# A layer with a product-key expert mixer: which engine makes the one-hot groups, which half rows come first, and how the forget gate's logits are multiplied

**Profile.** One profiled execution on the slowest core, in us unless ns is written; L12 is line 12 of the kernel. 1 busy time (PEld: TensorE's weight loads), 2 busy tenths in 40 slices (PEclk: granted clock), 3 DMA queues, 4 the chain that ended last, 5 costly groups with the idle time before them and its releaser, 6 DMA issues.

```text
span 2113.1 us, 20611 instructions
## 1 busy us (share of the span) xinstructions
PE 1738.2 (82%) x7557; PEld 1404.9 (66%) x7557; DVE 1475.2 (70%) x2011; ACT 773.1 (37%) x1410; POOL 731.8 (35%) x528
## 2 busy tenths in 40 slices
PE   6999999999999997998888843342435999999991
PEld 5888877888888886887877743332324666666660
DVE  5556354554566645589999989998797566666668
ACT  5444445556554545200332228895751000000000
POOL 0000000000000000055666687777475444444455
PEclk9999999999999999999999975555555999999995
DMA  7555434645656554399999999999697999999999
GB/s 252 192 187 179 142 138 155 226 167 199 199 206 210 182 190 161 109 409 404 380 421 421 420 421 422 421 405 423 264 413 243 410 409 409 409 409 409 409 405 347
DMA packets 183637, 643.24 MB, mean 304 GB/s; under 512 B 21091, under 2 KB 21747, under 8 KB 149875
## 3 DMA queue, kind: packets, MB, share of 16 engines
q0 software_dynamic: 74944, 408.45, 47.8%
q1 hardware_dynamic: 108418, 233.42, 30.8%
q10 hardware_dynamic: 176, 0.07, 0.0%
HBM read 639.80 MB, written 2.10 MB: 304 GB/s over the span
## 4 chain that ended last, share of the span: by engine, by line
PE 43%; DMA 23%; DVE 19%; POOL 6%; ACT 5%; issue 3%; DVEq 0%; ACTq 0%; POOLq 0%
PE ps L1434 35%; DMA late<-in_peer_v,rope 19%; DVE late L1306 9%; POOL late L441 6%; DMA late<-in_peer_u,mask 3%; PE ps L1654 3%; DVE resid L1389 3%; ACT att L853 1%; PE ps L1716 1%; PE ps L1693 1%; PE ps L1469 1%; ACT stage L853 1%; DMA late<-in_peer_u,expert_idx 1%; DVE stage L1356 1%; ACT att L860 1%
## 5 line engine op out<-in xcount | busy, mean ns | idle before, releaser
L1434 PE MATMUL ps<-weight_parts,rowsT_parts 128*128 128x512 f32 x3264 | 757.4, 392 | 1.4 <-DVE rowsT_parts L1169 1.4
L1434 PEld LDWEIGHTS ps<-weight_parts,rowsT_parts 128*128 128x128 f32 x3264 | 612.3, 189 | 129.7 <-issue 1.8
L909 DVE TENSOR_TENSOR weight_parts<-weight_ring,weight_parts 128x1024 fp32r<-128x1024 f32 x272 | 331.1, 1224 | 335.9 <-ACT weight_parts L489 334.4
L1740 PE MATMUL ps<-normed,late 128*128 128x512 f32 x1024 | 442.0, 595 | 0.7 <-ACT late L828 0.7
L489 ACT ACTIVATE weight_parts<-weight_ring 128x1024 fp32r<-128x1024 f32 x272 | 286.9, 1060 | 370.0 <-PE ps L1434 369.5
L1740 PEld LDWEIGHTS ps<-normed,late 128*128 128x128 f32 x1024 | 302.5, 296 | 139.7 <-issue 2.7
L1306 DVE CUSTOM_DVE_ANT_0 late<-late,normed 128x2048 f32<-128x2048 f32 x159 | 357.5, 2287 | 9.6 <-DMA late<-in_peer_u,expert_idx 4.4
L441 POOL DMA_INDIRECT late<-in_peer_v,rope x256 | 260.9, 1019 | 263.3 <-DVE resid L1389 240.3
L441 POOL DMA_INDIRECT late<-in_peer_u,expert_idx x128 | 212.6, 1661 | 228.7 <-DVEq L1246 105.0
L441 POOL DMA_INDIRECT late<-in_peer_u,mask x128 | 250.9, 1960 | 92.8 <-DVE tri L1306 51.5
L1389 DVE SCALAR_TENSOR_TENSOR resid<-late,tri,resid 128x1024 f32<-128x1024 f32 x128 | 164.4, 1284 | 89.2 <-DMA late<-in_peer_v,rope 89.2
(11 more groups left out here) (238 smaller groups left out, 1282.5 us busy)
## 6 DMA issues: line engine op xcount, KB each, us to landing
weight_ring<-in_w_in SPq DMA_DIRECT2D x88, 1024.0 KB, 4.9
normed<-in_peer_v SPq DMA_DIRECT2D x128, 512.0 KB, 6.8
weight_ring<-in_w_out SPq DMA_DIRECT2D x16, 1024.0 KB, 5.1
weight_ring<-in_w_peer_q SPq DMA_DIRECT2D x13, 1024.0 KB, 5.7
weight_ring<-in_w_mkv SPq DMA_DIRECT2D x8, 1024.0 KB, 4.9
weight_ring<-in_w_fox_up SPq DMA_DIRECT2D x8, 1024.0 KB, 5.0
weight_ring<-in_w_ret_up SPq DMA_DIRECT2D x8, 1024.0 KB, 5.0
weight_ring<-in_w_mq SPq DMA_DIRECT2D x4, 1024.0 KB, 5.3
```

What stands on the lines that cost most here:

```text
L909: V.tensor_tensor(ws[:, 1, n % NRING], raw[:, n // 2 % NRING, n % 2 * KU:(n % 2 + 1) * KU], ws_hi[:, n % NRING], ALU.subtract).then_inc(lo ...
L1434: ins = T.matmul(ps[:, 2 * par + t, :], hTs[:, rp, k0 + KU * i + kk, t * P:(t + 1) * P], ws[:, wp, n % NRING, kk, :], start=i == 0 and kk ...
L1740: ins = T.matmul(ps[:, 2 * t + b, :], wide0[:, i // 64, :, i % 64] if t == 0 else wide1[:, :, i], vdense[i % NVD][:, b * CW:(b + 1) * CW], ...
```

**Old kernel.**

- median of 3 runs: 2113.23 us (2111.76 to 2118.49)
- profiled execution: 2114.84 us, span 2113.1 us
- PE busy: 1738.2 us, 82%
- DVE busy: 1475.2 us, 70%
- ACT busy: 773.1 us, 37%
- POOL busy: 731.8 us, 35%
- DMA: 643.24 MB, mean 304 GB/s

**Computes.**

```python
proj = h @ w_in                                   # (256, 2048) @ (2048, N_IN); 8 columns of it are ff
log_f = jax.nn.log_sigmoid(ff.astype(jnp.float32) + b_forget.astype(jnp.float32))
cum_logf = jnp.cumsum(log_f.transpose(0, 2, 1), axis=-1)
...
# _peer_block: 128 experts for each token, e_idx and gate from two top-16 lists
act = jnp.einsum('tkd,td->tk', peer_u[ii], hh)
w = gg * jax.nn.gelu(act)
return jnp.einsum('tk,tkd->td', w, peer_v[ii])    # the output adds this to x
```

**Change tried.** It has three parts. In the second tile, groups 32 to 55 go to ScalarE and VectorE in turn (even and odd) instead of three to one, and VectorE's places in its loop move a little. Behind the loop, one half row instead of four is added before the last eight groups and three instead of eight between them; the six buffers of half rows are numbered in another order, so that the first gathers use the space of another row buffer, and only the first 4 half rows instead of 12 have to be of tile 0. The forget gate's logits are made with the 16 or 8 weight columns stationary and 256 tokens moving, during chunk 7; VectorE copies the two parts (high and low weights), and two small products with a 16 x 8 table of ones fold and turn them, during chunk 8.

```diff
--- before.py
+++ after.py
@@ -53,7 +53,7 @@
 
     if q < NWG:
         return q % 4 != 3
-    return q < 2 * NWG - QT // GT and q % 4 != 3
+    return q < 2 * NWG - QT // GT and q % 2 == 0
 
 
 def hot_time(q):
@@ -61,8 +61,8 @@
     if q < NWG:
         return SLOTS + 17 + 15 * (q // 4) // 2
     if q < NWG + 16:
-        return SLOTS + 81 + (q - NWG) * 5 // 4
-    return SLOTS + 108 + (q - NWG - 16) * 9 // 4
+        return SLOTS + 82 + (q - NWG) * 11 // 8
+    return SLOTS + 112 + (q - NWG - 16) * 7 // 4
 
 
 def hots_before(q, act):
@@ -71,7 +71,7 @@
 
 PIECES = {n: p for p, n in enumerate([8, 12, 16, 20, 26, 31, 36, 41, 46] + [51 + 11 * i // 2 for i in range(12)])}
 GATES_AT = {50: 0, 114: 1}
-V_FIRST = 12
+V_FIRST = 4
 V_TILE = [0] * V_FIRST
 for _ in range(TT * SLOTS - V_FIRST):
     V_TILE.append(int((V_TILE.count(1) + 1) * (SLOTS - V_FIRST) <= (V_TILE.count(0) + 1 - V_FIRST) * SLOTS))
@@ -139,7 +139,7 @@
         mask = sb("mask", [P, 384])
         rope = sb("rope", [P, 2, TT, HD // 2])
         iota = sb("iota", [P, P])
-        delta = sb("delta", [40, 8])
+        delta = sb("delta", [40, 16])
         gains = sb("gains", [P, 3, KT])
         hgain = sb("head_gains", [P, 6])
         rgain = sb("ret_gain", [P, RETH])
@@ -202,7 +202,7 @@
         late = sb("late", [P, 38912])
         urows = [late[:, a:a + D] for a in [8192 + D * k for k in range(NG)] + [32768, 34816, 36864]]
         rows1 = [late[:, 36864:38912], hh[:, 0, :], hh[:, 1, :]]
-        vgath = [late[:, 32768 + HALF * k:32768 + HALF * (k + 1)] for k in range(NVG)]
+        vgath = [late[:, 32768 + HALF * k:32768 + HALF * (k + 1)] for k in (4, 5, 0, 1, 2, 3)]
         turned_u = [[late[:, 0:D], late[:, D:2 * D]], [late[:, 36864:38912]] * 2]
         vdense = [hh[:, :, :].rearrange("p t d -> p (t d)")[:, HALF * k:HALF * (k + 1)] for k in range(NVD)]
 
@@ -253,6 +253,7 @@
         hi_ready, lo_ready, raw_used = sem("hi_ready"), sem("lo_ready"), sem("raw_used")
         rows_hi, rows_lo, src_hi, src_lo = sem("rows_hi"), sem("rows_lo"), sem("src_hi"), sem("src_lo")
         wff_hi, wff_lo = sem("wff_hi"), sem("wff_lo")
+        ff_parts, ff_copied = sem("ff_parts"), sem("ff_copied")
         evacuated = [sem("evacuated0"), sem("evacuated1")]
         eps_set, hgain_ready = sem("eps_set"), sem("hgain_ready")
         chunk_ss, ss_summed = sem("chunk_ss"), sem("ss_summed")
@@ -467,7 +468,7 @@
                 if n >= NVG:
                     pool.wait_ge(vgathered, n - NVG + 1)
                 elif n % 2 == 0:
-                    last = max(m for m in range(TT * SLOTS) if ROW_SLOT[m] == NG + n // 2)
+                    last = max(m for m in range(TT * SLOTS) if ROW_SLOT[m] == NG + (n // 2 + 2) % 3)
                     pool.wait_ge(dotted, direct(last + 1))
                 c = V_TILE[n] * SLOTS + V_SLOT[n]
                 gather(vgath[n % NVG], v_halves, half_idx[:, c:c + 1], vg_ready[n % NVG])
@@ -1078,12 +1079,14 @@
                     norm_chunk(c % 2, c, c)
                 elif c < 8:
                     rope_chunk(c)
+                    if c == 7:
+                        dve.wait_ge(ff_parts, 1)
+                        V.tensor_copy(cq[0:16, :], ps[0:16, M + 2, 0:SEQ]).then_inc(ff_copied, 1)
                 elif c == 8:
 
                     dve.wait_ge(ff_done, 1)
-                    ff = ps[:, M + 2, 0:32].rearrange("p (t w h) -> p t w h", w=2, h=8)
-                    st.link(V.tensor_tensor(lx[:, :, :], ff[:, :, 0, :], bf[:, :].unsqueeze(1).to_broadcast([P, TT, 8]), ALU.add))
-                    V.tensor_tensor(lx[:, :, :], ff[:, :, 1, :], lx[:, :, :], ALU.add).then_inc(lf_x, 1)
+                    ff = ps[:, M + 3, 0:16].rearrange("p (t h) -> p t h", h=8)
+                    V.tensor_tensor(lx[:, :, :], ff, bf[:, :].unsqueeze(1).to_broadcast([P, TT, 8]), ALU.add).then_inc(lf_x, 1)
                     dve.wait_ge(lf_e, 1)
                     st.mark(V.scalar_tensor_tensor(lf[:, :, 0:8], lx[:, :, :], 0.0, le[:, :, :], ALU.min, ALU.subtract))
                     st.link(V.scalar_tensor_tensor(lf[:, :, 32:40], lx[:, :, :], 0.0, le[:, :, :], ALU.min, ALU.subtract))
@@ -1093,7 +1096,7 @@
                     dve.wait_ge(cum_done, 1)
                     st.link(V.memset(cq, 1.0))
                     st.mark(V.tensor_copy(cq[0:8, :], ps[0:8, M + 3, 0:SEQ]))
-                    db = delta[:, :].unsqueeze(2).to_broadcast([40, 8, SEQ])
+                    db = delta[:, 0:8].unsqueeze(2).to_broadcast([40, 8, SEQ])
                     st.link(V.scalar_tensor_tensor(rh, db, -1.0, ps[0:40, M + 3, 0:SEQ].unsqueeze(1).to_broadcast([40, 8, SEQ]),
                                                    ALU.mult, ALU.mult))
                     V.tensor_copy(rh[0:8], db[0:8]).then_inc(cum_ready, 1)
@@ -1390,14 +1393,12 @@
                                        ALU.mult, ALU.add).then_inc(vgathered, 1)
 
             dve.wait_ge(weighted, 3)
-            for n in range(2):
-                add_gathered(n)
             weigh(1, 2)
-            for n in range(2, 4):
-                add_gathered(n)
+            add_gathered(0)
             for q in range(2 * NWG - QT // GT, 2 * NWG):
                 make_hot(q)
-                add_gathered(q - 2 * NWG + V_FIRST)
+                if q % 2 and q < 2 * NWG - 1:
+                    add_gathered((q - 2 * NWG + QT // GT) // 2 + 1)
             dve.wait_ge(weighted, 4)
             for n in range(V_FIRST, TT * SLOTS):
                 if n == DENSE_ADDS:
@@ -1477,17 +1478,18 @@
                 units(c, 0, 6)
                 if 1 <= c <= 8:
                     transpose_stage(c - 1)
+                if c == 7:
+                    pe.wait_ge(wff_lo, 1)
+                    for k in range(KT):
+                        for rp in range(2):
+                            n = 8 if rp else 16
+                            ins = T.matmul(ps[0:n, M + 2, 0:SEQ], wffs[:, k, :, :].rearrange("p w n -> p (w n)")[:, 0:n], hTs[:, rp, k, :],
+                                           start=k == 0 and rp == 0, stop=k == KT - 1 and rp == 1, skip_group_check=True)
+                    ins.then_inc(ff_parts, 1)
                 if c == 8:
-                    pe.wait_ge(wff_lo, 1)
-
+                    pe.wait_ge(ff_copied, 1)
                     for t in range(TT):
-                        for k in range(KT):
-                            for rp in range(2):
-                                n = 16 - 8 * rp
-                                ins = T.matmul(ps[:, M + 2, t * 16:t * 16 + n], hTs[:, rp, k, t * P:(t + 1) * P],
-                                               wffs[:, k, :, :].rearrange("p w n -> p (w n)")[:, 0:n],
-                                               start=k == 0 and rp == 0, stop=k == KT - 1 and rp == 1,
-                                               skip_group_check=True)
+                        ins = T.matmul(ps[:, M + 3, t * 8:(t + 1) * 8], cq[0:16, t * P:(t + 1) * P], delta[0:16, 8:16], start=True, stop=True)
                     ins.then_inc(ff_done, 1)
                 if c == 9:
 
@@ -1761,7 +1763,8 @@
     i, j = np.arange(SEQ)[None, :], np.arange(SEQ)[:, None]
     dec = np.exp(lg[:, None, None].astype(np.float64) * np.abs(i - j)) * (j // RET_CHUNK <= i // RET_CHUNK)
     dec = np.concatenate([dec[:, 0:P, :], dec[:, P:SEQ, P:SEQ]], axis=2).astype(f)
-    delta = np.zeros((40, 8), f)
+    delta = np.zeros((40, 16), f)
+    delta[np.arange(16), 8 + np.arange(16) % 8] = 1
     delta[np.arange(8), np.arange(8)] = 1
     delta[32 + np.arange(8), np.arange(8)] = 1
     iota = np.tile(np.arange(P, dtype=f), (P, 1))
```

**Forecast.** VectorE was taken to pace the gathers, about 410 GB/s of transfers to limit the dense stage, and TensorE to have no idle time at the forget logits; 10 + 4 + 4.5, about 18 us, gave 2095 us, range 2086 to 2105.

**After the run.** New time over old: 0.9883, so faster.

The kernel after takes 2090.16 us (median of 4 runs, 2087.95 to 2095.69), the kernel before 2115.17 us (4 runs, 2111.76 to 2118.49): ratio 0.9883, 95% interval 0.9863 to 0.9903, that is 24.7 us (20.5 to 29.0) less. The profiled executions differ by 27.3 us, 2113.1 against 2085.8 us of span.

The account below looks back on a forecast made before the run.

Parts of the forecast that it names:

- groups in turn: Second tile's gathers, rows 208 to 256: ending VectorE's 18.4 us of waits against 9.8 us more work gains 9 to 11 us.
- forget logits: Forget gate's logits: 9.2 us for 64 products become 3.8 us plus folds below 1 us, saving 4 to 5 us.
- half rows: Before the dense stage: dense starts 14 us earlier, eight more half rows cost 10 or 11 us, net 3 us plus 1.
- The rival by which VectorE's added work would pace: Second tile's gathers: VectorE, 95% busy, paces with 9.8 us more; half rows left cost 11 us; 2121 us; slower given 0.02.
- the buffers' order: Before the dense stage: the half rows' earlier buffer gains 1 us more.

**Why the prediction was right, and why its sum was too small.**

The measured outcome, 24.7 us (20.5 to 29.0) less, has three causes, and their gains, each measured alone, add up to 23.5 us: groups in turn 11.4 us (7.0 to 16.1), the forget logits 8.5 us (5.3 to 11.4), the half rows 3.6 us (0.2 to 7.2). The prediction said 18 us and 2095 us, with a range of 2086 to 2105 us; measured were 2090.16 us. Of the 6.7 us that its sum was short, the forget logits account for 4.0 us and the groups for 1.4 us. The rest lies inside the intervals.

**Groups in turn: right.** VectorE makes a share of the one-hot groups inside the loop that frees the gathers' row buffers, and each of its groups needs a buffer that TensorE's product of an earlier group (the spread) sets free. The prediction held that VectorE's four waits, 18.4 us, for spreads that ScalarE was late with paced the gathers, that six groups more cost VectorE 9.8 us, and that 9 to 11 us remain. All four waits vanished, and the 48 last row products and what lies among them took 129.2 instead of 139.6 us. With only the groups put in turn this was 129.6 us. The mechanism is the waiting and not the share of the work: with VectorE's groups only put later, and none given to it, the waits for spreads fell to 9.2 us and the kernel was 6.1 us faster (3.0 to 9.3). The rival by which VectorE's added work would pace, because it was 95% busy already, did not win: VectorE did become busy throughout (128.0 us of the 130 us from 1437 us), but the time it added was less than the waits it ended. The DMA engines' share in this stretch rose from 0.87 to 0.97 as well, so which of the two paces it now is open. The 2121 us given for that rival do not follow from the two costs named with it: 9.8 and 11 us on top of 2113 us are 2134 us, and only with the 14 us of an earlier dense start taken off does it come to 2120 us.

**Half rows: right in kind and, as far as the wide interval tells, in size.** The prediction set 14 us of an earlier dense start against 10 to 11 us for eight more half rows behind it, net 3 us, and 1 us for the buffers' order. The dense products began 14.5 us sooner behind the row products, and 9.4 us came back before the end (11.9 us with this part alone, which was 3.6 us faster, 0.2 to 7.2). The 1 us for the buffers' order was not measured by itself. The reading that made this possible is that in the dense stretch both TensorE (10.00 us busy of 10) and the DMA engines (share 1.02 to 1.03, 410 GB/s) are full: what is not gathered before has to be moved after. A stretch of the kernel after (its length; busy us of PE, PEld, DVE, ACT, POOL; granted clock; DMA share; GB/s):

```profile
1700.00:1710.00 10.00, 10.00 (x25) 6.79 (x24) 6.18 (x6) 0.00 (x0) 4.66 (x5) 1.00 1.03 411
```

**Forget logits: the direction right, the term mis-sized.** The prediction took 4 to 5 us, from the products' own time. Those took 9.39 us and take 4.3 us with the folds, 5.0 us less, so that sum came out. What it missed is TensorE's clock. While 64 products of 16 or 8 moving columns ran, the granted clock fell from 1.00 (2.4 GHz) to 0.50 (1.2 GHz). Even the 5.0 us are therefore only in part the products' own: at the pace that they had before the fall all 64 would take an estimated 7.0 us, so some 2.4 us of the 9.39 us were the clock's. The 96 large products behind them took 24.61 instead of 22.07 us. Behind the first attention logits the clock was at 0.50 once more and cost 3 us, in three of the four profiles with the old logits. Attention began 10.1 us sooner: 5.0 us at the logits, 2.5 and 3.0 us behind them, less some 0.5 us by which the kernel after came later to the logits. With the new logits alone the kernel was 8.5 us faster. With their products run twice (8.1 us with the folds, longer than the 7.0 us above), the clock stayed at 1.00 and attention still began 7.0 us sooner than before. The rows that show it were in the profile of before: a granted clock of 0.50 from 225 to 230 us with TensorE busy for 5.00 of 5.00 us. The profile page's 40 slices hide it, since their clock digit is 9 there. The step that failed was to price an instruction by its own duration alone. The Trainium skill, "TensorE: Matmul & The Clock Gate", section "What's actually happening", says that "the default state is throttled, and activity releases the throttle". The trace agrees in so far as the clock fell while each product moved only 16 or 8 columns, and it shows that a TensorE whose record is busy without a gap can still lose its clock.

What stays open: the old form of the logits loses the clock, and neither the length of the stretch (7.7 us of the new products kept it) nor weights of 128 x 128 alone (the large products load them too) explains that. Whether it is the narrow moving side or the weight loads without a pause (5.00 of 5.00 us) was not tried apart. Nor is it shown that the second fall, around 270 us, comes from the old logits themselves: it stands in the three profiles in which the first attention logits began at 265.86 us or later, and in none of the four in which they began at 264.47 us or earlier, one of which has the old logits. Of the 1.7 us between attention and the parts no cause was looked for, and kernels without any edit there differ by up to 2.3 us in it.

**What to carry to other kernels.**

An engine that makes a share of the work inside the loop that frees buffers should not come to its share before the other engine has done its own: look in the waits for few, long, equal ones (four of 2.9 to 5.2 us here), and turn the shares or move the places until they go. A run of products with a moving side of a few columns cost more here than it lasted: read the granted clock in stretches of 5 us in and behind such a run, and try the few columns as the stationary side. Where the last stage fills the DMA engines, starting it sooner pays only for what is not left over into it.

**What the runs showed of the hardware.**

GpSimd's issue of a half row took 0.94 us with VectorE idle, 1.14 us between VectorE's adds and groups, and once 6.52 or 6.53 us, in all seven kernels. In the kernels before and after, and in the one with the half rows' part alone, VectorE did six adds without a pause at that time. GpSimd in the kernel after (start us, us), and the long issue in the kernel before:

```profile
1583.29 1.14 POOL L442 DMA_INDIRECT late<-in_peer_v,rope  x1 [3.31 <-DVE resid L1392]
1587.74 6.52 POOL L442 DMA_INDIRECT late<-in_peer_v,rope  x1 [3.31 <-DVE resid L1392]
1594.57 0.94 POOL L442 DMA_INDIRECT late<-in_peer_v,rope  x1 [0.30 <-issue]
...
1624.51 6.52 POOL L441 DMA_INDIRECT late<-in_peer_v,rope  x1 [1.68 <-DVE resid L1389]
```

VectorE's last add of the six, which reads two inputs from SBUF, and the next add, in the kernel after:

```profile
1592.16 1.29 DVE L1392 SCALAR_TENSOR_TENSOR resid<-late,tri,resid 128x1024 f32<-128x1024 f32 x1
1600.18 1.29 DVE L1392 SCALAR_TENSOR_TENSOR resid<-late,head_v,resid 128x1024 f32<-128x1024 f32 x1 [6.74 <-DMA late<-in_peer_v,rope]
```

The issue ends at 1594.26 us, 0.8 us behind the end of the adds at 1593.45 us; in the kernel before it ends at 1631.03 us, 0.8 us behind theirs at 1630.22 us. In the 10 us from 1590 us the DMA engines' share was 0.53, and VectorE then waited 6.7 us. An issue among VectorE's long products, which read two inputs from SBUF as well, took 1.9 to 2.2 us and also ended 0.8 us behind one of them (1587.66 against 1586.86 us in the kernel before), although the next product had begun by then.

The Trainium skill, "SBUF — State Buffer", section "SBUF: two separate sides", tells of a port pair that VectorE and GpSimd share: a VectorE operation with two SBUF inputs and a GpSimd operation that reads SBUF exclude each other on it for a whole instruction. The trace agrees in where the waits end. The half rows' indices lie in SBUF, but no run shows through which port the issue reads them, and none has a pause between the adds, so the cause is argued and not shown.
